# Where VectorE's pooling steps are placed among the projections and gates of a backbone kernel

### What does this kernel compute?

```python
def multiscale_pool(u):                       # POOL_WINDOWS = (2, 4, 8, 16), 64 channels each
    ...
    for gi, w in enumerate(POOL_WINDOWS):
        lo = jnp.clip(t - w // 2, 0, L)
        hi = jnp.clip(t + w - w // 2, 0, L)
        csg = cs[..., gi * POOL_GC:(gi + 1) * POOL_GC]
        mean = (csg[:, hi] - csg[:, lo]) / cnt
        outs.append(mean - uf[..., gi * POOL_GC:(gi + 1) * POOL_GC])
    ...
# in token_mixers
    u = along_grid(multiscale_pool, d_in, rows, vertical=True)
    y_d = jnp.einsum("blgc,gcd->blgd", u.reshape(B, L, POOL_GROUPS, POOL_GC), p["pool_w"])
    y_d = y_d.reshape(B, L, D_MODEL) * p["pool_scale"]
    gates = jax.nn.sigmoid(merge).reshape(B, L, N_BRANCH, D_MODEL)
    merged = gates[..., 0, :] * y_a + gates[..., 1, :] * y_b + gates[..., 2, :] * y_c + gates[..., 3, :] * y_d
    return merged @ p["w_o"], s_final
```

### Which lines change?

Four of the 13 steps of `ch` 0 are now issued ahead of the gates, while TensorE is at D's projection. The others, of both halves, come at every even unit only: those left of `ch` 0 at units 0, 2, ... 16, and the 17 of `ch` 1 at units 24, 26, ... 56. Before, a step came at every unit from 0 to 12 and from 24 to 40. No instruction is added or taken away.

```diff
     dve.wait_ge(S["ua"], (l, 3, 1))
     pool0, pool1 = pooling_steps(K, l, 0), pooling_steps(K, l, 1)
+    for _ in range(4):
+        next(pool0)
     for n, (m, g, j) in enumerate(G_ORDER):
-        if n < 24:
-            next(pool0, None)
-        else:
-            next(pool1, None)
+        if n % 2 == 0:
+            next(pool0 if n < 24 else pool1, None)
         key = (l, m, g, j)
```

### Where does the old version spend its time?

How to read it: one execution, slowest core, us unless ns; L and a number is a source line. 1 busy time by engine, 2 the same in 40 slices (tenths; PEclk the granted TensorE clock), 3 DMA queues, 4 the chain that set the end, 5 groups by cost and what they waited for, 6 DMA issues and landing times.

```text
span 2437.5 us, 35915 instructions; the slowest of 8 cores (2428.2 to 2437.5 us)
## 1 busy us (share of the span) xinstructions
PE 2122.0 (87%) x12400; PEld 1000.9 (41%) x12400; DVE 1150.6 (47%) x1562; ACT 788.8 (32%) x1141; POOL 897.1 (37%) x929
## 2 busy tenths in 40 slices
PE   1586878879999999999989587787999999999997
PEld 0343533334444444444445353333444434444443
DVE  1567795793336212221266559579333632222226
ACT  1575745222224210011147564622222331101111
POOL 2566651684444231110146436158444410000011
PEclk9897988999999999999999898899999999999999
DMA  9448333133222554223264952512421322222214
GB/s 214 89 90 123 58 68 80 27 71 68 35 51 54 93 105 83 48 54 50 59 154 93 163 133 45 104 26 39 100 35 24 81 44 41 42 35 35 44 31 138
DMA packets 69664, 178.39 MB, mean 73 GB/s; under 512 B 31472, under 2 KB 44528, under 8 KB 60272
## 3 DMA queue, kind: packets, MB, share of 16 engines
q0 software_dynamic: 18544, 95.82, 24.9%
q1 hardware_dynamic: 50944, 80.28, 12.5%
HBM read 236.25 MB, written 35.65 MB: 112 GB/s over the span
## 4 chain that ended last, share of the span: by engine, by line
PE 70%; DVE 11%; issue 7%; ACT 5%; DMA 4%; POOL 1%; SPq 1%; DVEq 0%; ACTq 0%; POOLq 0%
PE ps L791 46%; PE ps L1185 12%; PE ps L1143 4%; PE ps L1125 3%; DMA wp<-wt 2%; DVE wk L1782 2%; DVE ntmp L770 1%; PE ps L688 1%; PE ps L1003 1%; DMA ub<-stg 1%; PE ps L883 1%; DVE wk L1790 1%; DVE rr L1793 1%; DVE sg_t L1716 1%; SPq L2170 1%
## 5 line engine op out<-in xcount | busy, mean ns | idle before, releaser
L791 PE MATMUL ps<-h,wp 128*128 128x512 bf16 x6272 | 1455.3, 387 | 149.2 <-POOL h L711 36.5
L791 PEld LDWEIGHTS ps<-h,wp 128*128 128x128 bf16 x6272 | 612.8, 99 | 924.6 <-issue 242.5
L1934 DVE TENSOR_TENSOR act<-ps,sil 128x512 bf16<-128x512 f32 x176 | 121.4, 692 | 483.2 <-PE ps L791 473.6
L607 POOL DMA_DIRECT2D wp<-wt x120 | 66.9, 558 | 709.1 <-PE ps L791 529.2
L1442 ACT ACTIVATE sil<-ps 128x512 f32<-128x512 f32 x176 | 104.6, 597 | 643.1 <-PE ps L791 643.1
L1185 PE MATMUL ps<-act,wp 128*128 128x512 bf16 x1408 | 305.5, 379 | 4.1 <-DVE act L1934 4.1
L1430 ACT ACTIVATE sg<-ps 128x512 f32<-128x512 f32 x256 | 152.9, 597 | 439.0 <-PE ps L791 308.6
L1872 DVE SCALAR_TENSOR_TENSOR x<-ps,mod,x 128x512 f32<-128x512 f32 x192 | 144.1, 751 | 241.5 <-PE ps L1185 194.1
L1185 PEld LDWEIGHTS ps<-act,wp 128*128 128x128 bf16 x1408 | 137.5, 98 | 171.1 <-issue 5.9
L1852 POOL TENSOR_TENSOR mt<-mt,pr 128x512 f32<-128x512 f32 x96 | 138.0, 1437 | 162.3 <-DVE pr L1827 161.4
L1827 DVE TENSOR_TENSOR pr<-ps,sg 128x512 f32<-128x512 f32 x128 | 88.3, 690 | 141.5 <-ACT sg L1430 73.5
(11 more groups left out here) (149 smaller groups left out, 2152.7 us busy)
## 6 DMA issues: line engine op xcount, KB each, us to landing
wp<-wt POOLq DMA_DIRECT2D x52, 1024.0 KB, 10.8
wp<-wt POOLq DMA_DIRECT2D x48, 512.0 KB, 6.1
x<-xT SPq DMA_DIRECT2D x8, 2048.0 KB, 16.9
wp<-wt POOLq DMA_DIRECT2D x16, 704.0 KB, 7.5
xs<-x SPq DMA_DIRECT2D x4, 2048.0 KB, 8.1
x<-xs SPq DMA_DIRECT2D x4, 2048.0 KB, 14.2
yT<-yb SPq DMA_DIRECT2D x32, 256.0 KB, 2.6
ub<-stg SPq DMA_DIRECT2D x8, 768.0 KB, 11.2
```

What stands on the lines that cost most here:

```text
L791: i = K.pe.e.matmul(K.ps[bank][:], lhsT=wt[:, off + kc * step:off + kc * step + 128], rhs=K.h[:, kc, GS[g]], start=(kc == 0), stop=(kc == ...
L1934: dve.e.tensor_tensor(out=K.ffa[:, jj, GS[g]], in0=K.ps[2 * (u % 2) + 1][:], in1=K.sil[u % 2][:], op=ALU.mult).then_inc(*S["fact"].up((l, ...
```

### How long did it take before?

| quantity | value |
|---|---|
| median of 3 runs | 2444.15 us (2439.65 to 2675.14) |
| the profiled execution's own time | 2438.73 us |
| its span, slowest core | 2437.5 us |
| PE busy | 2122.0 us (87%) |
| DVE busy | 1150.6 us (47%) |
| POOL busy | 897.1 us (37%) |
| ACT busy | 788.8 us (32%) |
| PE's share of the chain that ended last | 70% |

### What happened to the run time?

Faster: a run takes 2.3% less time than it did.

The changed kernel takes 2383.57 us (median of 4 runs, 2381.95 to 2385.08) against 2441.9 us (median of 4 runs, 2437.88 to 2675.14). In some executions the cores of one die or of both show a lower granted clock and the time is longer, as in the 2675.14 us, and such runs are left out of all ratios and comparisons here. The ratio is 0.9766, 95% interval 0.9747 to 0.9786, so the kernel is faster by 2.1 to 2.5%. The profiled execution took 2384.31 us (before 2438.73), with a span of 2383.1 us (before 2437.5), 54.4 us less.

The account below looks back on a forecast made before the run. VectorE was taken to bound the kernel where the change acts, busy 19.94 us from 490 to 510 us. Saving 28 us a layer, 56 in all, less about 4, gave 2443 - 52 = 2391 us, range 2381 to 2411.

Parts of the forecast that it names:

- 28 us a layer: Gates, product 0 to 43: running at TensorE's pace instead of VectorE's saves 28 us a layer, 56 in all.
- The 90.5 us: Product 0 to 43 at TensorE's pace: 23 x 2.16 + 8 x 1.94 + 9 x 2.16 + 3 x 1.94, against 118.55 before.
- what was taken off for GpSimd's additions and late products: Gates: about 4 us of the 56 do not come, as additions stretch to 3.4 us and VectorE waits for them.
- the starting value: Whole kernel before the change: 2443 us, from which 52 us were subtracted to give 2391.
- The tightest place: D's units 28 to 31, named tightest where VectorE waits for GpSimd's addition two products back.
- the case of a pair longer than TensorE's 4.2 us: Gate unit pairs: a 3.64 us step exceeds TensorE's time by some 0.7 us, which three pairs of banks absorb.
- should cost nothing: Ahead of product 0: four early steps fit into the 17.07 us in which VectorE idles, at no cost.
- The other side: Late steps hold up D's units or additions: 2.5 us net loss per step, near 2465 us; over 2% slower: 0.02.

### Why was the prediction right?

The prediction was 2391 us, range 2381 to 2411, faster by over 2% at 0.66. It came out at 2383.57 us, ratio 0.9766: inside the range, 7 us below its centre.

- **Main cause of the outcome.** In the kernel before, VectorE had a pooling step of 1.2 to 3.6 us beside the product of 0.69 us in 30 of the first 41 gate units of each layer, on average 3.3 us together (an estimate: 2.6 us a step and 0.65 a product), against 2.16 us of TensorE, and so it set the pace. TensorE waited 23 times for a product between 420 and 560 us, 25.5 us in all; with steps at every second unit it waits once, 0.8 us. With the spacing alone, and no early steps but the memset, the kernel took 2382.52 us, as fast as the whole change.
- **The size.** The prediction said 28 us a layer were to be had, since 118.55 us from product 0 to 43 would become 90.5 at TensorE's pace. They became 91.71, and by product 59 another 1 us had been caught up: 27.9 us a layer, with 54.4 us off the profiled span. The 90.5 us were themselves 1 us too long: with the pooling's work taken out it is 89.42 us. Product 0 comes 2.24 us after its unit's last matmuls start (422.98 to 425.22 us in the changed kernel), product 23 only 1.02 us after (472.62 to 473.64), so the 23 units between take 48.42 us and not 23 x 2.16. That the 28 us and the 27.9 agree so closely is in part luck: 29.1 us a layer were to be had, and 1.3 were lost.
- **The step that was mis-sized** is what was taken off for GpSimd's additions and late products, 4 us over both layers. With the pooling's work taken out, product 59 came only 1.3 us a layer earlier after product 0, so 2.5 us was right. The additions are stretched all the same: 12.54 us for five of them between 482 and 495 us, where one undisturbed takes 1.27. But a product waits only for the addition two before it, and TensorE only for the product three before it, and this slack swallows nearly all: products did wait for an addition, 0.65 to 0.78 us at a time, without TensorE waiting for them.
- **The distance from 2391 to 2383.57 us** is then 1.5 us of this step, 2.1 us of the 90.5 us in two layers, and 2.4 us of the starting value: 2443 us is the time of no run, and three runs of the kernel before, 2437.88, 2439.65 and 2444.15 us, have a mean of 2440.6. What is left, 1.5 us, is within the interval of the ratio, which spans 52 to 62 us of gain.
- **The tightest place** was named wrongly: D's units 28 to 31. TensorE did not wait there. Its one wait in each layer, 0.8 us, came in layer 0 at unit 47, behind three of the longest steps in a row, 3.65, 3.14 and 3.26 us at units 40, 42 and 44, which is the case of a pair longer than TensorE's 4.2 us that the prediction had left to the three pairs of banks.
- **The early steps**, put into VectorE's idle time ahead of product 0, "should cost nothing": true, VectorE still idles 1.19 us ahead of product 0 with them. One of the four, the memset, stood there before as well. They also bring nothing beside the spacing. Alone, with a step at each later unit, they were worth about 7 us in a single run (2432.14 against 2439.42 to 2440.76 us): 3.2 us a layer between products 0 and 23, and nothing in the second half of the pooling (59.38 against 59.36 us).
- **Rate or latency.** With two steps at each even unit, fewer products had a step ahead of them than before (14 a layer against 30), yet the whole gain was lost (ratio 1.0024, 0.9998 to 1.005). What helped is that a pair of units now carries one step.
- **The other side**, with steps delivered late holding up D's units or the merge, did not come about: the pooled values of the second channel half are ready at unit 56, and the first unit that reads them is 67.

The Trainium skill, page "SBUF — State Buffer", section "Who interferes with whom", says that a VectorE instruction with two SBUF inputs contends with a GpSimd instruction that reads SBUF, and that the order of issue decides which of the two is blocked. The traces agree as to who is slowed: additions of 1.27 us take 3.4 us on average in seven beside the pooling of the kernel before (23.80 us), and the same 64x2048 multiplication takes 2.29 us with GpSimd idle and 2.76 us when it starts during an addition. That the order of issue decides it, no run here isolates.

### What carries over to other kernels?

Long work that fills in on the engine that empties PSUM is to be sized per TensorE unit: step plus products, over as many units as the step's spacing, must on average be below TensorE's time for these units, here 3.9 us (25 steps of 65.5 us in all, and two products of 0.65 us to each) against 3.9 to 4.3. When it is, single steps of up to 4.2 us vanish in three pairs of banks, and three steps of 3.1 to 3.7 us, each two units after the last, cost 0.8 us; when it is not, the excess is paid at each unit. Spread the chain towards its deadline (here the first reader), one step at a time: two in a row cost more than the same steps apart, even at the same rate (65.75 against 59.38 us for the same 17 steps and 20 units).

### What did the runs show that had not been expected?

With two steps in a row TensorE's single waits grew to 3.55 and 4.98 us, and each of these was followed by matmuls at the lower clock: eight took 2.97 and 3.57 us instead of 1.89, and the granted clock was 0.50 from 520 to 525 us, 0.69 from 505 to 510. But the length of the single wait does not decide it. TensorE's timeline of the same run shows, after waits of 3.08 and 3.61 us:

```profile
448.95 2.47 PE L791 MATMUL ps<-h,wp 128*128 128x512 bf16 x8 [3.08 <-DVE macc L1828]
...
452.07 2.61 PE L791 MATMUL ps<-h,wp 128*128 128x512 bf16 x8
...
496.50 1.89 PE L791 MATMUL ps<-h,wp 128*128 128x512 bf16 x8 [3.61 <-DVE pr L1830]
```

After the 3.61 us the matmuls ran at full pace, after the shorter wait they did not. And in the kernel before, where no wait for a product is over 2.04 us, the clock stayed at 1.00 from 410 to 690 us, in layer 0, but fell in layer 1, to a mean of 0.91 from 1680 to 1700 us; TensorE's timeline and the busy times there:

```profile
1677.90 1.89 PE L791 MATMUL ps<-h,wp 128*128 128x512 bf16 x8 [1.77 <-DVE mt L1827]
1679.62 0.38 PE L1116 MATMUL ps<-ud_out,wd 128*128 128x512 bf16 x1
1682.04 2.80 PE L791 MATMUL ps<-h,wp 128*128 128x512 bf16 x8 [2.04 <-DVE pr L1827]
```
```profile
1680.00:1700.00 20.00, 14.53 (x58) 5.67 (x58) 19.91 (x13) 3.59 (x6) 14.55 (x5) 0.91 0.26 48
```

Nor did the lower clock cost anything there: from product 0 to 43 both layers took 118.55 us, since VectorE set the pace.

The two-in-a-row kernel was some 18 us slower than the one with the early steps alone (2450.29 against 2432.14 us). In layer 0 it was slower by 8.6 us from product 0 to 43 (123.94 against 115.38). Of these, 6.4 us lie between products 23 and 43, where VectorE is still the pace, and 4.5 of them are its own steps: the same 17 took 49.7 us instead of 45.3. The other 2.2 us lie between products 0 and 23. There the pooling was over at 451.6 us while TensorE was at the lower clock (the 2.47 and 2.61 us above), and VectorE sat idle for 2.39 us until the next sigmoid. So in these runs the lower clock cost time only where TensorE was the pace. Why the second of two steps in a row is longer, no run isolates.

The Trainium skill, page "TensorE: Matmul & The Clock Gate", section "HAM oscillation — how this bites in real kernels", describes such an order of events for waits on DMA: a wait that is long enough throttles the array, and the next block starts cold. Here the waits are on VectorE, and the 2.97 and 3.57 us agree with it; the 1.89 us after a wait of 3.61 us, and the 2.80 us after one of 2.04, show that more than the length of one wait counts. What it is, these runs don't tell.
